# Two projections end class by class, and the stage behind each norm begins in halves of two classes

### What does this kernel compute?

```python
mix = (g_ssd * y_ssd + g_sc * y_sc) @ w_o              # 8 weight units
x = x + gt1 * rmsnorm(mix, mix_post_g)
h = rmsnorm(x, ffn_pre_g) * (1.0 + sc2) + sh2
u = causal_dwconv(h @ w_up, ffn_conv_w, ffn_conv_b)    # 44 weight units
u_gate, u_val = jnp.split(u, 2, axis=-1)
f = (jax.nn.silu(u_gate) * u_val) @ w_down             # 22 weight units
x = x + gt2 * rmsnorm(f, ffn_post_g)
...
hn = rms_norm(h, norm_w)                               # h is the x of above
proj = hn @ w_in                                       # 48 weight units
```

### What was edited?

- The last five units of each projection (`OUTER`), not the last two, are held back and run class by class: classes 0 and 1 first, then 2, then 3, with the transposes of classes 0 and 1 between.
- So that five and four further units can be split ahead, a table `home` gives some units places of their own in memory free at that time (seven for each norm), with the unit whose end frees the place.
- Behind the norm the first four units (`AHEAD`) run in halves: the columns of classes 0 and 1 for all four (the transposes of classes 2 and 3 between), then the columns of classes 2 and 3. `opening` is gone. In the attention stage two of them have banks 2 and 3.
- ScalarE and VectorE do the norm, the scaling and the split class by class. The feed-forward stage keeps its tokens in class order; each tap of its convolution is two VectorE instructions and not one.
- Some loads of the attention stage are issued later.

```diff
+        home = {U_WO + 1: (wide_o[5], U_WO - 1), U_WO + 2: (pair_slots[0], U_WO),
+                U_WO + 3: (wide_o[0], U_WO), U_WO + 4: (wide_o[1], U_WO), U_WO + 5: (wide_o[2], U_WO),
+                U_WO + 6: (wide_o[3], U_WO), U_WO + 7: (pair_slots[1], U_WO + 1),
...
+            return home.get(u, (pair_slots[u % 2], u - 1))
...
-                pool.wait_ge(units_done, 1 + u - 1)
-                split(u, u % 4, u % 2, 16 * (u // 4 + 1))
+                slot, dead = home_of(u)
+                pool.wait_ge(units_done, 1 + dead)
+                if u == U_UP + 1:
+                    pool.wait_ge(mix_steps, 1 + 4 * DB)
+                if u == U_UP + 4:
+                    pool.wait_ge(n1["lo"], DB)
+                if u == U_ATT + 4:
+                    pool.wait_ge(n2["lo"], DB)
+                split(u, u % 4, slot, 16 * (u // 4 + 1))
...
                     out, w = ps[:, 2 * r + hv], slice(hv * S, (hv + 1) * S)
-                    nc.tensor.matmul(out, x_hi[:, q], w_hi[:, slot, w], start=first, stop=False)
-                    nc.tensor.matmul(out, x_hi[:, q], w_lo[:, slot, w], start=False, stop=False)
-                    mm = nc.tensor.matmul(out, x_lo[:, q], w_hi[:, slot, w], start=False, stop=last)
+                    nc.tensor.matmul(out, x_hi[:, q], hi[:, w], start=first, stop=False)
+                    nc.tensor.matmul(out, x_hi[:, q], lo[:, w], start=False, stop=False)
+                    mm = nc.tensor.matmul(out, x_lo[:, q], hi[:, w], start=False, stop=last)
...
+            def turn_rows(n, r):
+
+                pe.wait_ge(n["rows"], r + 1)
+                for b in range(DB):
+                    mm = nc.tensor.transpose(ps[:, 2 * r + b // 4, b % 4 * P:(b % 4 + 1) * P],
+                                             br[:, r, b * P:(b + 1) * P], ident)
+                mm.then_inc(n["turned"], 1)
+
+            def two_classes(u, bank, pair, n, ks=range(KT)):
+
+                if pair == 0 and ks[0] == 0:
+                    pe.wait_ge(split_done, u + 1)
+                cols = slice(2 * pair * P, 2 * (pair + 1) * P)
+                hi, lo = home_of(u)[0]
+                for k in ks:
+                    if k % 4 == 0:
+                        pe.wait_ge(n["lo"], ((3, 4), (6, 8))[pair][k // 4])
+                    w = slice(k * P, (k + 1) * P)
+                    nc.tensor.matmul(ps[:, bank, cols], hi[:, w], h_hi[:, k, cols],
+                                     start=(pair == 0 and k == 0), stop=False, skip_group_check=True)
+                    nc.tensor.matmul(ps[:, bank, cols], hi[:, w], h_lo[:, k, cols], start=False, stop=False,
+                                     skip_group_check=True)
+                    mm = nc.tensor.matmul(ps[:, bank, cols], lo[:, w], h_hi[:, k, cols], start=False,
+                                          stop=(k == KT - 1), skip_group_check=True)
+                if pair and ks[-1] == KT - 1:
+                    mm.then_inc(units_done, 1)
+
+            def across_norm(n, u, operands, units, banks, then):
+
+                def step(m, r):
+                    if r == 0:
+                        pe.wait_ge(split_done, u + m + 1)
+                    mm = one_class(r, u + m, *operands[m], False, m == OUTER - 1)
                     if r == NT - 1:
                         mm.then_inc(units_done, 1)
-                    elif m == 1:
+                    elif m == OUTER - 1:
...
+                for m, r in ((0, 0), (1, 0), (2, 0), (3, 0), (0, 1), (1, 1), (4, 0), (2, 1), (3, 1), (4, 1)):
+                    step(m, r)
+                for m in range(4):
+                    step(m, 2)
+                turn_rows(n, 0)
+                step(4, 2)
+                step(0, 3)
+                turn_rows(n, 1)
+                for m in range(1, OUTER):
+                    step(m, 3)
+                two_classes(units, banks[0], 0, n)
+                two_classes(units + 1, banks[1], 0, n)
+                turn_rows(n, 2)
+                two_classes(units + 2, banks[2], 0, n, range(4))
+                turn_rows(n, 3)
+                two_classes(units + 2, banks[2], 0, n, range(4, KT))
+                two_classes(units + 3, banks[3], 0, n)
+                for m in range(AHEAD):
+                    two_classes(units + m, banks[m], 1, n)
+                    then(m)
...
+            across_norm(n1, U_WO + DB - OUTER, [(mix_hi[:, k], mix_lo[:, k]) for k in range(DB - OUTER, DB)],
+                        U_UP, (0, 1, 2, 3), lambda m: None)
...
                 for j in range(4):
-                    unit(U_UP + 4 * i + j, (U_UP + j) % 2, j, (ffn_taps, 8 * (i - 1) + 2 * j + 2))
+                    unit(U_UP + 4 * i + j, (U_UP + j) % 2, j, (ffn_taps, 16 * (i - 1) + 4 * j + 4))
...
-            opening((U_ATT, U_ATT + 1), (R_ATT, R_ATT + 1), h_hi, h_lo, n2["lo"], 1, 1,
-                    (n2["full_act"], 1), (n2["full_dve"], 1))
-            follow(0, 1)
-            for x in range(4, 2 * N_ATT):
+            across_norm(n2, U_DOWN + FF_PAIRS - OUTER,
+                        [(act_hi[:, k], act_lo[:, k]) for k in range(FF_PAIRS - OUTER, FF_PAIRS)],
+                        U_ATT, [att_bank(0, j) for j in range(AHEAD)], lambda j: follow(0, j))
+            for x in range(8, 2 * N_ATT):
                 half(0, x)
-                if x == 7:
+                if x == 9:
...
                     A(br[:, r], xr[:, r], ACT.Square, accum_out=small[:, 20 + r:21 + r]).then_inc(n["squared"], 1)
...
+                    root(m, 20, r)
+
+                def full(r):
+                    act.wait_ge(n["turned"], r + 1)
+                    if r >= 2:
+                        act.wait_ge(n["lo"], 2 * (r - 2) + 2)
+                    for b in range(4, DB):
+                        ins = A(hn[:, r % 2, b * P:(b + 1) * P], ps[:, 2 * r + 1, (b - 4) * P:(b - 3) * P],
+                                ACT.Identity, scale=scale(b), **shift(b))
+                    ins.then_inc(n["full_act"], 1)
...
+                def hi(r, hv):
+                    act.wait_ge(n["full_act" if hv else "full_dve"], r + 1)
+                    A(h_hi[:, 4 * hv:4 * hv + 4, r * P:(r + 1) * P],
+                      hn[:, r % 2, hv * S:(hv + 1) * S].rearrange("p (b i) -> p b i", b=4),
+                      ACT.Copy).then_inc(n["hi"], 1)
+
+                product(0, 0)
+                product(1, 1)
+                residual(0, 2)
+                residual(1, 3)
+                full(0)
+                hi(0, 0)
+                hi(0, 1)
+                product(2, 4)
+                full(1)
+                hi(1, 0)
+                hi(1, 1)
+                product(3, 5)
+                residual(2, 6)
+                residual(3, 7)
+                full(2)
+                full(3)
+                hi(2, 0)
...
-                    inverse(NORM_A[r], 16, r)
...
                     dve.wait_ge(n["scaled"], r + 1)
                     TT(xr[:, r], xr[:, r], br[:, r], ALU.add).then_inc(n["added"], 1)
-                inverse(NORM_B[2], 28, 2)
-                rows(1)
-                rows(2)
-                inverse(NORM_B[3], 28, 3)
...
-                def full(b):
-                    dve.wait_ge(n["turned"], b + 1)
-                    if b >= 4:
-                        dve.wait_ge(n["lo"], b - 3)
-                    TS(hn[:, b % 4], ps[:, b], scale(b), shift(b), ALU.mult,
-                       *((ALU.add,) if shift(b) is not None else ())).then_inc(n["full_dve"], 1)
-
-                def lo(b):
-                    dve.wait_ge(n["hi"], b + 1)
...
+                residual(0, 0)
+                residual(1, 1)
+                rows(0, 2)
+                rows(1, 3)
+                full(0)
+                lo(0, 0, 1)
+                lo(0, 1, 2)
                 full(1)
-                lo(0)
-                for b in range(3, DB, 2):
-                    full(b)
-                    lo(b - 2)
-                    lo(b - 1)
-                lo(DB - 1)
+                lo(1, 0, 3)
+                lo(1, 1, 4)
+                residual(2, 4)
+                residual(3, 5)
+                rows(2, 6)
+                rows(3, 7)
+                full(2)
+                full(3)
+                lo(2, 0, 5)
+                lo(3, 0, 6)
...
+                        for k, late in ((1, 1), (0, 2)):
+                            if k == 0:
+                                dve.wait_ge(ffn_taps, 16 * i + 4 * j + 2)
+                            w = col("ffn_w", 16 * i + 4 * j + k)
+                            same, before = slice(late * P, S), slice(0, S - late * P)
+                            STT(fcv[:, j, same], ps[:, j, before], w, fcv[:, j, same], ALU.mult,
+                                ALU.add).then_inc(ffn_taps, 1)
+                            carried = fcv[:, j, 0:late * P].rearrange("p (r i) -> p r i", r=late)[:, :, 1:P]
+                            past = ps[:, j, S - late * P:S].rearrange("p (r i) -> p r i", r=late)[:, :, 0:P - 1]
```

(162 more changed lines are left out.)

37 lines of the change are left out of this document (10 added, 27 removed).

### Where does the old version spend its time?

How to read it: one execution, slowest core, us unless ns; L and a number is a source line. 1 busy time by engine, 2 the same in 40 slices (tenths; PEclk the granted TensorE clock), 3 DMA queues, 4 the chain that set the end, 5 groups by cost and what they waited for, 6 DMA issues and landing times.

```text
span 1559.6 us, 21459 instructions
## 1 busy us (share of the span) xinstructions
PE 1504.3 (96%) x7486; PEld 1229.7 (79%) x7486; DVE 800.7 (51%) x964; ACT 542.0 (35%) x859; POOL 974.2 (62%) x949
## 2 busy tenths in 40 slices
PE   3899999999999999999899999999899999999998
PEld 3688888888888888877688888888678888888876
DVE  5647666576566557331645555400373573836534
ACT  3353461362263121111522222200343645545432
POOL 1565666665765778676577777766557554545442
PEclk9899999999999999999899999999899999999999
DMA  8243433533533334224132222322342221111231
GB/s 334 83 132 106 142 122 129 162 113 110 186 108 113 105 133 162 95 82 149 57 105 94 94 94 94 107 96 95 104 164 94 68 68 68 67 67 67 74 116 54
DMA packets 65610, 172.08 MB, mean 110 GB/s; under 512 B 5616, under 2 KB 22128, under 8 KB 64912
## 3 DMA queue, kind: packets, MB, share of 16 engines
q1 hardware_dynamic: 45792, 151.47, 28.3%
q10 hardware_dynamic: 19760, 19.86, 4.0%
HBM read 167.05 MB, written 4.26 MB: 110 GB/s over the span
## 4 chain that ended last, share of the span: by engine, by line
PE 92%; DVE 4%; issue 1%; POOL 1%; DMA 1%; ACT 0%; SPq 0%; DVEq 0%; POOLq 0%
PE ps L501 17%; PE ps L504 17%; PE ps L503 17%; PE ps L518 6%; PE ps L520 6%; PE ps L519 6%; PE ps L792 3%; PE ps L793 3%; PE ps L794 3%; PE ps L940 2%; PE ps L966 2%; PE ps L952 1%; DVE acc L1539 1%; PE ps L689 1%; DVE xr L1890 1%
## 5 line engine op out<-in xcount | busy, mean ns | idle before, releaser
L468 POOL TENSOR_SCALAR w_hi<-raw 128x512 fp32r<-128x512 f32 x472 | 324.0, 705 | 560.4 <-PE ps L504 266.4
L473 POOL TENSOR_TENSOR w_lo<-raw,w_hi 128x512 fp32r<-128x512 f32 x472 | 655.3, 1410 | 0.0
L501 PE MATMUL ps<-h_hi,w_hi 128*128 128x512 f32 x984 | 390.2, 397 | 5.4 <-DVE h_lo L1565 4.2
L504 PE MATMUL ps<-h_hi,w_lo 128*128 128x512 f32 x984 | 384.1, 390 | 0.0
L503 PE MATMUL ps<-h_lo,w_hi 128*128 128x512 f32 x984 | 383.8, 390 | 0.0
L501 PEld LDWEIGHTS ps<-h_hi,w_hi 128*128 128x128 f32 x984 | 185.2, 188 | 49.2 <-issue 8.4
L504 PEld LDWEIGHTS ps<-h_hi,w_lo 128*128 128x128 f32 x984 | 185.1, 188 | 39.1
L503 PEld LDWEIGHTS ps<-h_lo,w_hi 128*128 128x128 f32 x984 | 185.4, 188 | 38.7 <-issue 1.4
L518 PE MATMUL ps<-h_hi,w_hi 128*128 128x512 f32 x368 | 148.4, 403 | 0.4 <-POOL w_lo L473 0.4
L520 PE MATMUL ps<-h_hi,w_lo 128*128 128x512 f32 x368 | 143.7, 390 | 0.0
L519 PE MATMUL ps<-h_lo,w_hi 128*128 128x512 f32 x368 | 143.4, 390 | 0.0
(11 more groups left out here) (259 smaller groups left out, 2332.6 us busy)
## 6 DMA issues: line engine op xcount, KB each, us to landing
raw<-stream SPq DMA_DIRECT2D x236, 512.0 KB, 3.2
ada_raw<-ada SPq DMA_DIRECT2D x64, 256.0 KB, 3.5
ada<-ada SPq DMA_DIRECT2D x16, 512.0 KB, 9.1
abc<-acs_dram ACTq DMA_DIRECT2D x16, 512.0 KB, 6.5
x_tok<-x SPq DMA_DIRECT2D x1, 2048.0 KB, 8.1
xr<-x_classes ACTq DMA_DIRECT2D x1, 2048.0 KB, 10.2
x_dram<-xr ACTq DMA_DIRECT2D x1, 2048.0 KB, 10.8
x_res<-x_dram ACTq DMA_DIRECT2D x2, 1024.0 KB, 7.7
```

The costliest lines, as they stand in the source:

```text
L468: ins = nc.gpsimd.tensor_scalar(w_hi[:, slot, w], raw[:, raw_slot, w], 1.0, 1.0, ALU.mult, ALU.mult).then_inc(split_hi, 1)
L473: ins = nc.gpsimd.tensor_tensor(w_lo[:, slot, w], raw[:, raw_slot, w], w_hi[:, slot, w].bitcast(F32), ALU.subtract)
L501: nc.tensor.matmul(ps[:, bank], w_hi[:, slot, w], x_hi[:, k0 + k], start=start and k == 0, stop=False)
L504: mm = nc.tensor.matmul(ps[:, bank], w_lo[:, slot, w], x_hi[:, k0 + k], start=False, stop=stop and k == tiles - 1)
```

### How long did it take before?

| | before |
|---|---|
| median of three runs | 1561.71 us (1561.55 to 1561.75) |
| profiled execution | 1561.39 us |
| its span | 1559.6 us |
| TensorE matmul (PE) busy | 1504.3 us (96%) |
| TensorE weight load (PEld) busy | 1229.7 us (79%) |
| VectorE (DVE) busy | 800.7 us (51%) |
| ScalarE (ACT) busy | 542.0 us (35%) |
| GpSimd (POOL) busy | 974.2 us (62%) |
| PE idle before the transposes of L819 (two norms) | 14.4 us |
| PE idle before `opening`, L538 | 3.0 us |
| PE idle before L554, at the start | 26.9 us |
| granted TensorE clock, mean | 0.989 |

### Did it help?

Run time stayed within half a per cent, down by 0.21%.

The changed kernel takes 1558.86 us, median of 14 runs (1556.88 to 1560.58), against 1561.84 us (1561.3 to 1563.01) of the kernel before, also 14 runs. The ratio is 0.9979, 95% interval 0.9972 to 0.9986: 3.0 us or 0.2% faster, where 19 us had been forecast.

What follows compares the result with a forecast made beforehand. TensorE, busy 96% of the span, was taken to bound the kernel. 27 us lost at two norms, less 2, 2.6 (half units) and 3.5 (attention waits), gave about 19 us saved: 1543 us, 8 times in 10 between 1537 and 1552.

Steps and rivals of the forecast that it cites:

- the chain of the norm: At both norms, VectorE's steps chained by their durations before the change: each wait about 1 us or less, clock stays up.
- The lost time before the change: At the norms after output and down projections: about 14 us lost at each, together 27 us, partly through the lowered clock.
- Classes and half units as cover: Classes 0 and 1 normalised behind 13.6 us of matmuls of classes 2 and 3; those behind 11 us of half units.
- The price of half units: Behind each norm: 96 matmuls become 192 of 256 columns at 0.12 us each, costing 1.3 us more per norm.
- The way to lose that I named: Half-unit matmuls 0.21 us apart, like fp32 ones: 384 add 35 us, not 2.6; kernel about 1576 us. Chance of slower: 0.07.
- The start of the attention stage: First four units end 2.8 us apart, VectorE needs about 5.5 us per unit: about 3.5 us of new waits.
- Weight splitting stays hidden: Weight splitting on GpSimd was to stay hidden, adding nothing to the sum.
- VectorE's longer tap code stays hidden: In the feed-forward stage, VectorE's longer tap code was to stay hidden, adding nothing to the sum.

Runs made afterwards that it cites:

- run 113: Not a follow-up run: 113 counts the instructions VectorE had run in 280 us of the feed-forward stage before the change, against 186 after.

### Why was the prediction wrong?

Forecast were 1543 us and a gain of 19 us; measured were 1558.86 us and 3.0 us.

**The main cause.** The step that failed was the chain of the norm, the steps of VectorE and ScalarE from the last sums to the rows that TensorE transposes. I worked it out with VectorE's durations of the kernel before, and it gave waits of about 1 us or less at each norm. The first residual's add (VectorE, two inputs in SBUF, 128x1024) takes 1.22 us alone and 1.37 us in the kernel before. In the changed kernel it took 8.84 us at the first norm and 9.17 us at the second, because GpSimd, given places in memory for units far ahead, split twelve and thirteen units without a gap and kept VectorE out until the last was done. TensorE ran out of matmuls and stood idle for 6.0 and 6.3 us, and then worked at half clock, for 2.5 and 2.2 us of extra time. With GpSimd made to hold its last two early units back until the first two adds were done, and nothing else altered, the first adds took 1.53 and 1.84 us, TensorE's waits before the transposes 0.7 us in all, and the kernel 1542.3 us, 0.9874 of the time before (the freed kernel below). With a gap of 0.16 us shortly ahead of the first add and GpSimd splitting right through it, the kernel took 1541.5 us. The prediction looked at whether GpSimd's splits are ready in time, and not at what a GpSimd that never waits does to VectorE. Why the hardware keeps VectorE out behind a long chain, no run shows.

**The lost time before the change.** Forecast 14 us at each norm, 27 us together. By the working of the forecast, time from the last matmul of the projection to the first ordinary unit less the work in it, the rows give 14.4 us at the first norm and about 14 us at the second, so nearer 28 us. That the freed kernel gains 19 us agrees with this size: 28 less 0.7 us of waits before the transposes, 2.5 us for the half units, 0.9 us in the attention stage and 3.6 us behind a late weight unit (all below) is 20 us, about 1 us more than measured; that 1 us is not accounted for.

**Classes and half units as cover.** Matmuls in classes and in halves were to run while the rows are normalised. This was right: in the freed kernel the waits before all transposes add up to 0.7 us, and the granted clock is 1.00 in each window of 10 us from 730 to 760 us and from 1090 to 1120 us, around the transposes of both norms.

**The price of half units.** Right: 1.3 us more per norm were forecast for 192 matmuls of 256 columns in place of 96 of 512. A matmul of 256 columns started 0.12 us after the one before. The timeline of PE in the changed kernel:

```profile
753.24 0.28 PE L832 MATMUL ps<-h_hi,wo_hi 128*128 128x256 f32 x1
753.35 0.28 PE L834 MATMUL ps<-h_lo,wo_hi 128*128 128x256 f32 x1
753.47 0.28 PE L836 MATMUL ps<-h_hi,wo_lo 128*128 128x256 f32 x1
```

192 x 0.12 - 96 x 0.227 = 1.25 us per norm. (The forecast's own 0.222 us per matmul, 20 us divided by the 90 records in them, would have given 1.7 us; the starts lie 0.227 us apart.) The way to lose that I named, matmuls of half the columns at 0.21 us, did not come; by the same working it would have cost 37 us in all and not 35. I named the wrong risk.

**The start of the attention stage.** Forecast 3.5 us of new waits, because TensorE would end its units faster than VectorE can follow; measured 0.9 us, in the changed and in the freed kernel. The term was too large; why was not looked into.

**Weight splitting stays hidden.** Forecast at nothing. Not quite: the fourth of the five held-back units was not split in time at the first norm. TensorE waited 1.96 us, and the next eight matmuls started 0.43 us apart, 1.6 us more. These 3.6 us are in the freed kernel too, where its wait is 2.0 us. Against them stand the smaller wait in the attention stage (2.6 us) and the waits before the transposes (0.7 us where 2 us were allowed for), which nearly cancel them, so that the sum of 19 us came out in the freed kernel partly by luck.

**VectorE's longer tap code stays hidden.** Right: in 280 us of the feed-forward stage VectorE ran 186 instructions where it had run 113, with nearly the same busy time, and TensorE was busy all the while. The window before and after (length, busy us of PE, PEld, DVE, ACT and POOL with their instructions, granted clock, DMA share, GB/s):

```profile
800.00:1080.00 280.00, 280.00 (x1237) 231.86 (x1236) 106.64 (x113) 60.88 (x77) 207.60 (x207) 1.00 0.29 98
800.00:1080.00 280.00, 280.00 (x1237) 231.86 (x1236) 106.92 (x186) 51.26 (x77) 204.66 (x213) 1.00 0.30 99
```

### What carries over to other kernels?

An engine off the critical path that is given more room runs in a longer burst, and the burst can hit the engine on the path: ask of each buffer that is added what its producer will do with the time, and beside what. Where GpSimd and VectorE both read SBUF, durations taken from a profile in which GpSimd paused every few microseconds did not hold here for one in which it did not; a wait that made GpSimd stop shortly ahead of the critical VectorE instructions was worth 16 us, and TensorE's short waits for weights rose by 0.3 us. When an engine counts as busy the whole time, compare single durations of the same instruction (8.84 against 1.22 us) and not only idle times.

### What did the runs show of the hardware?

- VectorE, with two inputs in SBUF, normally got its turn when the running GpSimd instruction ended, although another followed at once: in all 97 such places of the kernel before (counted instruction by instruction in the trace), and in the 74 of the changed kernel that came after at most 10 gapless GpSimd instructions. After 14, 15, 39 and 43 gapless ones it lost 9, 8, 8 and 8 turns more in a row (adds of 10.47, 9.35, 8.84 and 9.17 us) and waited until GpSimd's chain ended.
- A gap of 0.15 us in GpSimd's chain set this back: after 10 and 11 instructions from such a gap the add took 2.12 and 2.02 us. A turn of VectorE did the same: adds that began after 13 and 14 gapless instructions, but about 2 us after VectorE's last turn, took 1.55 and 1.35 us. Counted from the later of the two, the change lies between 11 and 14 instructions (10.1 and 12.6 us). Each of these distances was seen once; what in the hardware does this is not shown by any run.
- A pause of TensorE of 1.96 us was followed by a granted clock of 0.57 in the 4 us behind it, as this window of the changed kernel shows:

```profile
718.00:722.00 4.00, 4.00 (x11) 3.14 (x12) 0.00 (x0) 0.00 (x0) 4.00 (x5) 0.57 0.39 133
```
